# Modulation weights loaded in pairs of column blocks, with the first two products reordered, in a decoder trunk

## The edit

The first 8 column blocks are loaded two at a time: one transfer brings the shift columns of a pair and one the scale columns, in rows of 256 elements instead of 128. The first pair comes ahead of unit 0's weights, the second between those and unit 1's. TensorE transposes column block 1 at once, writes the transposed identity 24 times into a bank that is not yet in use, and then takes the modulations with products in a fixed order: `WITH_COLS` names the (unit, block) steps between a modulation and its transpose, `AFTER_COLS` those behind the transpose. GpSimd makes unit 1's low half ahead of the samples of block 1, before it was block 2. ScalarE's and VectorE's orders are changed with it: `h_low(k)` follows `h_pre(k)` at once from block 1 on.

```diff
-COLS_AHEAD = 3
+WITH_COLS = {2: [(0, 0)], 3: [(0, 1)], 4: [(0, 3)], 5: [(1, 1)], 6: [(0, 4)], 7: [(0, 5)]}
+AFTER_COLS = {3: [(0, 2), (1, 0)], 5: [(1, 2), (1, 3)], 7: [(1, 4), (1, 5), (0, 6), (0, 7), (1, 6), (1, 7)]}
-LAG = 2
+        def ada_pair(k):
+            return span((YAB_AT, FFW_AT)[k // 2 % 2], 4096).rearrange("p (k m n) -> p k m n", k=KD, m=2)
             def load_ada(q):
-                if q >= ADA_SLOTS:
-                    sp.wait_ge(ada_used, q - ADA_SLOTS + 1)
-                dst = ada(q)
                 if q < KD:
+                    if q >= ADA_SLOTS:
+                        sp.wait_ge(ada_used, q - ADA_SLOTS + 2)
                     for m in range(2):
-                        sp.dma_start(dst.rearrange("p (k m n) -> p k m n", k=KD, m=2)[:, :, m, :],
-                                     w_ada[0, :, m * D + q * P:m * D + (q + 1) * P].rearrange("(k p) n -> p k n", p=P)
+                        sp.dma_start(ada_pair(q)[:, :, m, :],
+                                     w_ada[0, :, m * D + q * P:m * D + (q + 2) * P].rearrange("(k p) n -> p k n", p=P)
                                      ).then_inc(ada_loaded[q % ADA_SLOTS], 16)
...
             load_ada(0)
-            load_ada(1)
             load_w(0)
             load_ada(2)
-            load_ada(3)
             load_w(1)
-            for q in range(4, KD + ADA_SLOTS):
+            load_ada(4)
+            load_ada(6)
+            for q in range(KD, KD + ADA_SLOTS):
                 load_ada(q)
...
             for k in range(KD):
-                if k == LAG:
+                if k == 1:
                     low(1, 1, 8)
                 pool.wait_ge(gains_ready, k + 1)
                 sample_h(A1, 0, k, k + 1)
...
             cols_to_rows(1)
-            for k in range(KD):
-                if k + 1 < KD:
-                    cols_bias(k + 1)
-                h_high(k)
-                if k + 2 < KD:
-                    cols_to_rows(k + 2)
-                if k == 1:
-                    high_of(1)
+            cols_bias(1)
+            h_high(0)
+            cols_to_rows(2)
+            h_high(1)
+            cols_bias(2)
+            cols_to_rows(3)
+            high_of(1)
+            h_high(2)
+            cols_bias(3)
+            h_high(3)
+            for k in range(4, KD):
+                cols_to_rows(k)
+                if k % 2:
+                    h_high(k - 1)
+                cols_bias(k)
+                if k % 2:
+                    h_high(k)
...
                 h_pre(k)
+                if k == 1:
+                    h_low(0)
                 if k:
-                    h_low(k - 1)
-            h_low(KD - 1)
+                    h_low(k)
...
+            def keep_busy(out, times):
+                for _ in range(times):
+                    nc.tensor.transpose(out, ident[:], ident[:])
+
+            def cols_step(j, k, out):
+                if k == 0:
+                    low_made(pe, j)
+                if j == 0:
+                    pe.wait_ge(h_sample_ready, k + 1)
+                for w, x in ((whi, hhi), (wlo, hhi), (whi, hlo)):
+                    if j == 0 and w is whi:
+                        pe.wait_ge(hhi_ready if x is hhi else hlo_ready, k + 1)
+                    for t in range(NT):
+                        last = nc.tensor.matmul(out[:, t, 0:TW], w[:, j, k, :], x[:, k, t * TW:(t + 1) * TW],
+                                                start=(k == 0 and w is whi and x is hhi),
+                                                stop=(k == KD - 1 and x is hlo))
+                if k == KD - 1:
+                    last.then_inc(psum_full, 1)
...
                     modulate_cols(1)
+                    transpose_cols(1)
                     freed(n - 2)
                     freed(n - 1)
-                    products_of_two(0, [chunk_of(n), chunk_of(n + 1)], COLS_AHEAD, cols_and_sample)
+                    keep_busy(chunk_of(n)[:, 0, 0:P], 24)
+                    for k in range(2, KD):
+                        modulate_cols(k)
+                        for j, row in WITH_COLS[k]:
+                            cols_step(j, row, chunk_of(n + j))
+                        transpose_cols(k)
+                        for j, row in AFTER_COLS.get(k, ()):
+                            cols_step(j, row, chunk_of(n + j))
```

More of the change, by code:

```diff
@@ L633, in load_ada @@
                     b, k = q // KD, q % KD
-                    sp.dma_start(dst, w_ada[0, k * P:(k + 1) * P, b * 2048:(b + 1) * 2048]
+                    free = q - ADA_SLOTS
+                    sp.wait_ge(ada_used, free + 1 if free >= KD else free // 2 * 2 + 2)
+                    sp.dma_start(ada(q), w_ada[0, k * P:(k + 1) * P, b * 2048:(b + 1) * 2048]
                                  ).then_inc(ada_loaded[q % ADA_SLOTS], 16)
@@ L2363, in ada_ready @@
             def ada_ready(q):
-                loads = sum(2 if p < KD else 1 for p in range(q % ADA_SLOTS, q + 1, ADA_SLOTS))
-                pe.wait_ge(ada_loaded[q % ADA_SLOTS], 16 * loads)
+                first = q % ADA_SLOTS
+                if q < KD:
+                    pe.wait_ge(ada_loaded[first // 2 * 2], 32 * (q // ADA_SLOTS + 1))
+                else:
+                    loads = len(range(KD + first, q + 1, ADA_SLOTS)) + (4 if first % 2 == 0 else 0)
+                    pe.wait_ge(ada_loaded[first], 16 * loads)
             def modulate_cols(k):
@@ L2371, in modulate_cols @@
                     pe.wait_ge(mod_rows, k)
-                src = ada(k)
+                src, h = ada_pair(k // 2 * 2), k % 2 * P
                 for kk in range(KD):
                     j = kk % 4
-                    last = nc.tensor.matmul(modps[32 * j:32 * j + 32, 0:2 * P], cT[:, kk, :],
-                                            src[:, kk * 2 * P:(kk + 1) * 2 * P], start=(kk < 4), stop=(kk >= 4),
+                    last = nc.tensor.matmul(modps[32 * j:32 * j + 32, 0:2 * P].rearrange("p (m n) -> p m n", m=2),
+                                            cT[:, kk, :], src[:, kk, :, h:h + P], start=(kk < 4), stop=(kk >= 4),
                                             tile_position=(0, 32 * j), skip_group_check=True)
@@ L2408, in mod_transpose @@
                 last.then_inc(tps_full, 1)
[L2410 to L2421, removed]
             s = KD
```

## The program it belongs to

```python
D_MODEL = 1024; SEQ = 1024; DEC_BATCH = 8; D_FF = 4096; N_MOD = 6
c_act = silu(c)                                       # 1 prompt row and 8 sample rows
mod = (c_act @ w_ada + b_ada)[:, None, :]             # w_ada is 1024 x 6144
sh1, sc1, g1, sh2, sc2, g2 = split(mod, N_MOD)
h = rmsnorm(x, norm1_g) * (1 + sc1) + sh1
z = h @ w_in                                          # then split into u, gb, gc, v, ga, gg
...                                                   # pooling, short conv, Conformer conv -> y
x = x + g1 * (y @ w_out)
h = rmsnorm(x, norm2_g) * (1 + sc2) + sh2
x = x + g2 * (square(relu(h @ w_ff1)) @ w_ff2)
return rmsnorm(x, final_g), ...                       # and the new states
```

## Baseline

| | |
|---|---|
| time, median of 3 runs | 1051.17 us (1050.27 to 1053.32) |
| the profiled execution: its time, its span | 1051.17 us, 1049.3 us |
| mean granted TensorE clock | 0.991 of full speed |
| busy share: TensorE, VectorE, ScalarE, GpSimd | 97%, 79%, 42%, 22% |
| chain of work that ended last: TensorE | 88% |
| TensorE busy from 0 to 10, 20, 30, 40 us, each stretch of 10 us | 4.34, 6.33, 10.00, 5.64 us |
| granted clock in the same stretches | 1.00, 0.71, 0.78, 0.74 |
| rate of the transfers in them | 279, 286, 264, 287 GB/s |

### Its profile

One profiled execution on the slowest core, in us unless ns is written; L12 is line 12 of the kernel. 1 busy time (PEld: TensorE's weight loads), 2 busy tenths in 40 slices (PEclk: granted clock), 3 DMA queues, 4 the chain that ended last, 5 costly groups with the idle time before them and its releaser, 6 DMA issues.

```text
span 1049.3 us, 19258 instructions
## 1 busy us (share of the span) xinstructions
PE 1020.7 (97%) x7811; PEld 992.0 (95%) x7811; DVE 827.0 (79%) x1188; ACT 436.6 (42%) x640; POOL 233.7 (22%) x248
## 2 busy tenths in 40 slices
PE   6899999999999999999999999999999999999998
PEld 5687899999999989999999999999999999999997
DVE  5677799984577878776777677689988988988866
ACT  6441223212356456555545554564342433433222
POOL 3620000000001400000000000044554555555500
PEclk8899999999999999999999999999999999999999
DMA  9979843342335722644444534488546445424313
GB/s 277 311 248 354 243 99 81 89 104 60 82 82 163 201 60 102 186 154 144 152 140 132 178 113 154 152 270 239 158 133 180 131 140 160 127 82 173 130 41 123
DMA packets 118258, 161.21 MB, mean 154 GB/s; under 512 B 6953, under 2 KB 80120, under 8 KB 116105
## 3 DMA queue, kind: packets, MB, share of 16 engines
q1 hardware_dynamic: 112279, 146.26, 43.9%
q0 software_dynamic: 5808, 13.17, 6.8%
q10 hardware_dynamic: 82, 0.55, 0.2%
HBM read 110.41 MB, written 37.44 MB: 141 GB/s over the span
## 4 chain that ended last, share of the span: by engine, by line
PE 88%; DVE 4%; DMA 2%; SPq 2%; issue 2%; ACT 1%; POOL 0%; POOLq 0%; DVEq 0%; ACTq 0%
PE banks L2507 30%; PE banks L2624 24%; PE banks L2249 24%; PE banks L2664 3%; PE banks L2269 2%; DMA plain<-in_w_ada 1%; SPq L629 1%; PE banks L2397 1%; DVE split L2068 1%; DMA plain<-in_w_in 1%; PE banks L2375 1%; PE banks L2693 0%; DVE xT L2112 0%; PE banks L2281 0%; DVE xT L2115 0%
## 5 line engine op out<-in xcount | busy, mean ns | idle before, releaser
L2507 PE MATMUL banks<-split 128*128 128x262 f32 x2688 | 331.4, 285 | 4.7 <-issue 1.7
L2507 PEld LDWEIGHTS banks<-split 128*128 128x128 f32 x2688 | 328.7, 190 | 6.9 <-issue 2.9
L2624 PE MATMUL banks<-split 128*128 128x258 f32 x2352 | 283.3, 283 | 3.3 <-DVE xT L2112 1.6
L2624 PEld LDWEIGHTS banks<-split 128*128 128x128 f32 x2352 | 282.6, 189 | 3.9 <-issue 2.1
L2249 PEld LDWEIGHTS banks<-split 128*128 128x128 f32 x1629 | 256.8, 188 | 5.1 <-issue 3.4
L2249 PE MATMUL banks<-split 128*128 128x344 f32 x1629 | 260.8, 321 | 0.4 <-DMA split<-plain 0.4
L954 POOL TENSOR_TENSOR split<-plain,split 128x512 fp32r<-128x512 f32 x98 | 149.0, 1545 | 445.5 <-ACT split L1213 445.5
L1213 ACT ACTIVATE split<-plain 128x1024 fp32r<-128x1024 f32 x120 | 112.6, 949 | 170.2 <-PE banks L2624 138.4
L2115 DVE TENSOR_TENSOR xT<-xT,banks 128x516 f32<-128x516 f32 x180 | 123.1, 686 | 28.0 <-PE banks L2624 23.1
L1606 DVE SCALAR_TENSOR_TENSOR plain<-plain 128x1023 f32<-128x1023 f32 (+14 forms) x90 | 114.2, 1269 | 2.9
L2068 DVE TENSOR_TENSOR split<-plain,split 128x524 fp32r<-128x524 f32 x106 | 96.8, 918 | 2.2 <-ACT split L1305 1.9
(11 more groups left out here) (264 smaller groups left out, 809.4 us busy)
## 6 DMA issues: line engine op xcount, KB each, us to landing
plain<-hid_home SPq DMA_DIRECT2D x106, 262.0 KB, 3.5
hid_home<-xT SPq DMA_DIRECT2D x102, 262.0 KB, 3.5
plain<-in_w_ff SPq DMA_DIRECT2D x18, 1024.0 KB, 6.5
plain<-in_w_ada SPq DMA_DIRECT2D x16, 1024.0 KB, 7.9
plain<-in_w_ff SPq DMA_DIRECT2D x56, 256.0 KB, 3.8
plain<-in_w_in SPq DMA_DIRECT2D x17, 512.0 KB, 4.5
plain<-in_w_ada SPq DMA_DIRECT2D x16, 512.0 KB, 7.0
split<-plain POOLq DMA_DIRECT2D x15, 512.0 KB, 4.5
```

What stands on the lines that cost most here:

```text
L2507: last = nc.tensor.matmul(banks[:, bank + t, 0:width], weight(p, w, i), operand(p, x, pieces[n], t, width), start=(p in FIRST_OF_CHAIN and ...
L2624: last = nc.tensor.matmul(banks[:, bank + t, 0:QT], weight(p, h, 2 * kb + jj), halves(queue_piece(e, x))[:, t, 0:QT], start=(p in FIRST_OF ...
```

## On the chip

The kernel now needs 1.5% more time.

| | before | changed |
|---|---|---|
| time, median of 4 executions each | 1051.00 us (1050.27 to 1053.32) | 1067.72 us (1066.49 to 1068.18) |
| ratio | | 1.0153, 95% interval 1.0135 to 1.0171 |
| the profiled execution: its time, its span | 1051.17 us, 1049.3 us | 1068.18 us, 1066.3 us |
| mean granted TensorE clock | 0.991 | 0.987 |
| TensorE busy from 40 to 50, from 80 to 90 us | 9.97, 9.63 us | 4.16, 4.32 us |

What follows compares the result with a forecast made beforehand. Transfers bound the start, in the first 75 us; then TensorE runs almost without a gap, so delays reach the end. Added waits of +2.6 and 1.45 us sum to +4.0 us: 1055.0 us, range 1049.5 to 1059.5.

Steps and rivals of the forecast that it cites:

- the prediction's sum: Whole kernel: +2.6 us at block 1's products plus 1.45 us more exposed at unit 2's weights, +4.0 us in all.
- the first wait: Block 1's first products wait for GpSimd's samples behind unit 1's low half: 5.8 us without TensorE work, start 44.2, +2.6 us.
- the second wait: Unit 2's weights wait for unit 0's sums: two passes of unit 1 instead of three as cover, 1.45 us more exposed.
- What was owed behind it: At block 1's products: a modulation and a transpose, before done by then, still to do, 1.6 us.
- The gain: At the start: half the packets of the eight column blocks, so first projection weights land 2 us sooner.
- The forecast's other side: Everything starts 5 us sooner, clock held up by added turns, sample wait shrinks: about 1049 us; chance of faster 0.14.

## Afterwards

### Why the prediction was right in direction and wrong in size

The prediction said slower, 1055.0 us in a range to 1059.5, by two new waits of TensorE, which it put at +2.6 and +1.45 us. Both waits are there, and they are the main cause: the measured time was 1067.7 us because TensorE sat idle 5.84 us for GpSimd's samples of block 1, ahead of unit 0's products with that block, and 5.68 us for unit 2's weights (0.35 before), and ran slower behind each, 2.4 us in the first place (2.95, 0.90 and 3.91 us where 1.68, 0.53 and 3.10 had been needed) and 2.4 us in the second (14.06 against 11.62 us). With the cut of unit 1's low half put behind block 2's samples the kernel took 1062.7 us; with only the loads behind unit 2's low half held back, 1064.1 us; with both, 1061.1 us; with the 24 transposes of the identity left out too, 1056.8 us. These edits take back 10.9 of the 16.7 us by the medians, 10.5 by the ratios.

At the end of unit 2's products the changed trace is 16.3 us behind, where the prediction's sum had 4.0. The 12.3 us that it lacked lie in four places: 2.7 ahead of the first wait, 3.2 behind it, 3.9 in the second wait and 2.4 behind that.

- **The second wait was seen, and the step that failed most was to take its transfer at the old length: 1.45 us forecast, 5.3 us of additional idle time measured and 2.4 us of slower products behind it.** The prediction counted only TensorE's shorter cover, and that was right: the copy of unit 0's sums started 4.16 us ahead of the modulations behind units 0 and 1 before, and 2.72 us ahead of them now. But the accumulating transfer that brings unit 2's low half took 8.77 us instead of at most 4.9. The modulations now started 0.5 us ahead of its issue, where they had started 0.9 us behind it, and so released four loads of 1 MB 0.6 us behind it (2.05 us before). With the loads held back the transfer took 5.51 us and the wait was 2.42 us.
- **The first wait: its length was right, its start was not.** The prediction worked out 5.8 us from the release of the cut to the samples, and 5.84 us were measured; both parts of that sum held. But it had block 0's samples at 35.4 us, which they met (35.2), and let their products start at once, so that modulation 3 ended at 38.4 us. It ended at 41.1, and the products of unit 0 with block 1 started at 46.94 us and not at 44.2. The failed step was to put nothing else ahead of block 0's products. The 24 transposes of the identity ran from 34.31 to 37.1 us with modulation 2 right behind them, and the low half of block 0 was made only at 37.7 us. Left out of the kernel with both edits, the transposes gave back 1.2 us of this stretch, and TensorE then waited 1.2 us for the halves of block 0. The transposes had covered no wait for weights: with the pairs loaded, no such transposes and the old order, modulation 2 started at 34.90 us without waiting for a transfer.
- **What was owed behind it, 1.6 us, was right, and the clock was left out.** From the start of the products of unit 0 with block 1 (3.76 us later than before) to the end of units 0 and 1 (8.56 us later) another 4.8 us were lost. Of them 1.6 are the modulation and transpose still owed, 2.4 the slower products, and the rest small waits for the last operands.
- **The gain was of the right sign and useless.** The first projection weights were forecast 2 us sooner, a figure for which the prediction gave no row; they landed at 27.7 us instead of 29.79. The first products started 1.04 us sooner. But a pair holds two slots until both blocks are used: with the pairs alone in the order before, modulation 4 waited 1.65 us for the third pair, and the kernel was 0.16% slower (interval 0.04 to 0.29%), not faster.
- **What would have made it faster did not happen.** The forecast's other side was a start 5 us sooner with the clock held up. The start was 1 us sooner. The granted clock was full from 38 to 42 us and 0.50 from 46 to 50 us, behind the idle time. The transposes of the identity were not needed for the first: without them the first products also ran at full clock.

What stays open: 0.53% (0.37 to 0.69%) is left with all three edits. A part is probably the pairs'. Another is probably VectorE's order, which was not tried alone: it now makes a block's low half right behind the step before the high half, and so waits for ScalarE's high half in between (1.44 us for block 2 with all three edits), where it used to take the low half of the block before. With all three edits TensorE waited 3.3 us in all for high and low halves. And the medians moved less than the profiled executions: with both edits the profiled one took 1056.8 us, the fastest of four, and the others 1061 to 1062 us at a lower mean clock; in which stretch those lost it is not known.

### What to carry to other kernels

When a fixed order replaces a sliding one, walk it once with the slowest helper engine: for every wait of the bottleneck, ask which of its own steps releases that helper and what it does meanwhile. Here the same GpSimd order cost an idle 1.20 us where TensorE still had nine products, a transpose and a modulation to do, and 5.84 us where it had nothing. Then ask what a moved step triggers: four modulations that free a slot each start 4 MB of loads, and here the 512 KB transfer then in flight took 8.77 us, and 5.51 with the loads held back.

### What the runs showed of the hardware

- **An accumulating transfer beside loads.** The same 512 KB from one on-chip buffer into another took 4.6 to 5.5 us in the three kernels with the loads held back, and 8.8 to 8.9 us in the two in which four loads of 1 MB were issued 0.6 us behind it (8.77 in the changed kernel, 8.88 with only the cut of unit 1's low half moved). The Trainium skill's page "DMA: Bandwidth & Descriptors" (section "Queues, rings and completion order") says that each of the 16 engines takes turns between the queues that have work, a packet at a time; the traces fit that, since the accumulating transfers go through another queue than SyncE's loads and lost time to loads issued later.
- **The clock behind an idle time is not the same each time.** In four kernels, one trace each, the same 72 products took 14.06 us behind an idle 5.68 us and 12.95 behind 5.80, but 13.05 behind 2.35 and 11.62 behind 2.42 us. In the changed kernel the granted clock was 0.54 from 86 to 90 us and 0.60 from 90 to 94, so the array was mostly at 1.2 GHz there, and 1.00, 2.4 GHz, from 94 on. The Trainium skill's page "TensorE: Matmul & The Clock Gate" (section "Part 1: The HAM clock gate") calls the low level the default, which activity releases, and says that how many matmuls run slowly at a kernel's start differs from run to run; these rows, in the middle of a kernel, agree with both. Times vary with it: with only the cut moved, the mean clock of four executions went from 0.985 to 0.993 and their time from 1064.80 to 1059.98 us.
- **Row length and rate.** From 20 to 30 us the kernel before moved 264 GB/s in packets of 0.5 KB in the mean; the changed one, in packets of 0.9 KB in the mean, 352 GB/s. The higher rate did not help later, as the loads were then held by the slots: from 50 to 60 us the changed kernel moved 14 GB/s.
